# Row block 0's norm factor made first at four seams, the bias table's copy moved, an adaLN row loaded one place earlier, queries transposed ahead of keys

## The chip, the cores and the metric

The kernel runs on one core of a Trainium2 chip. Its engines work side by side and wait for each other through semaphores: TensorE (PE; matmuls and transposes), VectorE (DVE), ScalarE (ACT), GpSimd (POOL, unused here) and SyncE (SP, which issues nearly all DMAs). The metric is the device time of one execution in microseconds (us); below is the median of three.

## The reference

Two transformer blocks follow each other on x, 256 rows of 2048 numbers in float32. Cut to what matters here:

```
h = rms_norm(x, g_pre_mix) * (1 + scale_m) + shift_m        # adaLN: silu(c) @ w_ada + b_ada
z = h @ w_in;  o = [latent attention, gated linear attention] @ w_out
x = x + gate_m * rms_norm(o, g_post_mix)                     # "o"
h = rms_norm(x, g_pre_ffn) * (1 + scale_f) + shift_f         # "f1"
x = x + gate_f * rms_norm((silu(h @ w_gate) * (h @ w_up)) @ w_down, g_post_ffn)   # "y1"
# second block: no adaLN
x = x + rms_norm_2(mix(sparse attention + relative bias, pool) @ w_mix_out, ln_mix_post)   # "mix"
x = x + rms_norm_2(cross_attention(x, mem) @ w_xo, ln_x_post)                              # "xo"
x = x + rms_norm_2((silu(h @ w_gate) * (h @ w_up)) @ w_down, ln_ffn_post)                  # "y2"
```

In the gated linear attention the queries are multiplied by exp(cumulated decay), the keys by its inverse, and both are transposed for the scores. The sparse attention adds to its scores a bias that depends on the distance of query and key; the kernel writes a table of it to memory (rel_scratch) and reads it back shifted row by row (REL).

## The kernel before, in words

The 256 rows are two blocks of 128 (RB = 2, "row 0" and "row 1" below). A float32 product is made of three matmuls of rounded parts: a weight slab of 1 MB (raw) is rounded by ScalarE to wh, VectorE makes the rest wl = raw - wh, and PE adds wh x high, wl x high and wh x low. The lines that do this are 696 and 1096 (ACT), 2278 (DVE, a helper for all two-tensor operations) and 1461 to 1463 and 1867 to 1869 (PE).

Every engine's program is written by hand in one order, and each waits for semaphores. The weights come through a ring of four slots: SP issues the load of slab number r when the slab number r - 4 has been used up (its wl is made, or its row is added up, which counts slab_done). Slabs are used in the order in which they are loaded; there are two buffers of wh and wl.

The first feed-forward block works on 11 chunks of 512 hidden columns in two loops. In the first loop (4 passes) a pass also loads four rows of w_ada (adaLN's gate_f), which VectorE adds up into ACC (line 2295); in the second loop (5 passes) the saved matmuls of a seven-product scheme are used on two groups a pass instead of one. In both, VectorE makes sums and differences of gate and up weights (TB, line 2808 on) for the next products. A pass ends with the down part, four slabs, whose results VectorE adds to ROWB. Around the loop's end ScalarE only rounds slabs (hi).

At a seam, the end of a layer, the output of the layer (ROWB or PSUM banks) is squared and summed by row (ACT, psq), the sum of the parts is reduced (DVE, line 2407), rooted (ACT) and inverted (DVE, line 2331) for both rows at once; "weighing" multiplies by the post gain G (DVE, weigh and weigh_last); x_add (line 2432) puts factor x weighed output on X, 512 columns of a row at a time; then PE transposes X for the next layer (lines 1404 and 1416). At the f1 seam X is squared and normed once more, into ROWB, before the transposes.

The table's copy is one DMA of 3 MB on ScalarE's own DMA queue (q10 in the profile; SP's is q1), line 1029: 16 rows of 384 numbers, each written 128 times.

Of the kernel before, what the change touches and what calls it, by code (L numbers as in the profile page):

```python
# [18 lines left out]
ACT = mybir.ActivationFunctionType  # L19
# [3 lines left out]
P = 128  # L23
# [199 lines left out]
POST = ["o", "y1", "mix", "xo", "y2"]  # L223

# [20 lines left out]
def build(nc, A, out):  # L245
    ctx = ExitStack()
    with ctx:
# [203 lines left out]
        def _(sp):  # L451
# [98 lines left out]
            def ffn(gate, up, down, extra):  # L550
# [134 lines left out]
        def _(act):  # L685
# [31 lines left out]

            def post_square(name, c, ready=None):

                m = 4 * RB * POST.index(name) + RB * c  # L720
                for r in range(RB):
                    ready(r)
                    if m + r >= 4:
                        act.wait_ge(S("part_sq"), m + r - 3)
                    junk = JUNK2 if name == "o" else JUNK
                    f(junk[:, 512 * ((m + r) % 4):512 * ((m + r) % 4) + 512], ROWB[:, r, 512 * c:512 * c + 512], ACT.Square,
                      "part_sq", accum_out=psq[:, POST.index(name), r, c:c + 1])

            def post_root(name):

                j = NORMS.index(name)
                act.wait_ge(S("squared"), RB * j + RB)
                f(nstat[:, j, 1, :], nstat[:, j, 0, :], ACT.Sqrt, "rooted", scale=1.0 / D, bias=eps[:, 0:1])
# [137 lines left out]
            def qk_out():  # L871

                for k in range(4):
                    act.wait_ge(S("qk_turned"), k + 1)
# [127 lines left out]
            def last_squared(name, layer, done):  # L1002

                m, c = 4 * RB * POST.index(name) + RB * 3, CHUNK0[layer] + 3
                for r in range(RB):
                    act.wait_ge(slab_used, done) if r else act.wait_ge(S("last_row"), POST.index(name) + 1)
# [20 lines left out]
            chunk_left("o")  # L1027
            act.wait_ge(S("rel_row"), 2)
            act.dma_start(rel_d, relrow[:, :].unsqueeze(1).broadcast_to([NH, P, REL_W])).then_inc(S("rel_out"), 16)

            def ffn(k, pre, after, more, gain=None):

                if k == 0:
                    j = NORMS.index(pre)
                    for r in range(RB):
                        for c in range(4):
                            act.wait_ge(S("x_added"), 4 * r + c + 1)
                            if c + r:
                                act.wait_ge(S("x_sq"), 4 * r + c)
                            f(JUNK2[:, 512 * c:512 * c + 512], X[:, r, 512 * c:512 * c + 512], ACT.Square, "x_sq",  # L1040
                              accum_out=xsq[:, r, c:c + 1])
                            if (r, c) in ((1, 0), (1, 3)):
                                act.wait_ge(S("squared"), RB * j + r + (c == 3))
                                part = slice(0, 1) if c == 0 else slice(1, 2)
                                f(nstat[:, j, 1, part], nstat[:, j, 0, part], ACT.Sqrt, "row_rooted" if c == 0 else "rooted",
                                  scale=1.0 / D, bias=eps[:, 0:1])
# [336 lines left out]
        def _(pe):  # L1383
            st = Slabs()

            def turn(name, src, ready, groups=None, after=None):

                ready()
                for b in groups or range(TURN_N[name]):
# [8 lines left out]
                    if after and b == 0:  # L1398

                        for r in range(RB):  # L1400
                            pe.wait_ge(S("x_added"), added(after, 0, r + 1))
# [403 lines left out]
            def ffn(k, pre):  # L1805
# [33 lines left out]
                def down(j, ht=(HTh, HTl)):  # L1839
                    pe.wait_ge(S("hid_lo"), j * 2 + (b0 + 2))  # L1840
                    for n in range(4):
# [17 lines left out]
                        if n == 2:  # L1859
                            ada_skip()  # L1860
# [412 lines left out]
        def _(dve):  # L2273
# [137 lines left out]

            def add_chunk(name, c):

                dve.wait_ge(S("weighed"), 4 * RB * POST.index(name) + RB * (c + 1))
                for r in range(RB):
                    x_add(NORMS.index(name), r, c)

            def added_turn_lo(post, name, gain, between, left=lambda: None):

                add_chunk(post, 0)  # L2420
                add_chunk(post, 1)
# [294 lines left out]
            for c in range(4):  # L2716
                for s in range(4):
# [5 lines left out]
                    if c and s == 2:  # L2723
                        weigh("o", c - 1)
            weigh_last("o", "wout", 0)
            post_inv("o", lambda: weigh_last("o", "wout", 1))
            dve.wait_ge(S("weighed"), 4 * RB)
            j, n = NORMS.index("o"), NORMS.index("f1")
            for c in range(4):
                x_add(j, 0, c)  # L2730
            x_add(j, 1, 0)
            mod_fin(3)
            dve.wait_ge(S("x_sq"), 4)
            dve.tensor_reduce(nstat[:, n, 0, 0:1], xsq[:, 0, :], AX.X, ALU.add).then_inc(S("squared"), 1)
# [3 lines left out]
            dve.wait_ge(S("row_rooted"), 1)  # L2738
            dve.reciprocal(nstat[:, n, 2, 0:1], nstat[:, n, 1, 0:1]).then_inc(S("row_inv"), 1)
            dve.wait_ge(S("row_inv"), 1)  # L2740
            dve.wait_ge(S("x_added"), 4 * RB)
            dve.tensor_scalar(ROWB[:, 0, :], X[:, 0, :], nstat[:, n, 2, 0:1], None, ALU.mult).then_inc(S("normed"), 1)
            dve.wait_ge(S("x_sq"), 4 * RB)
            dve.tensor_reduce(nstat[:, n, 0, 1:2], xsq[:, 1, :], AX.X, ALU.add).then_inc(S("squared"), 1)
# [8 lines left out]
            def ffn(k, pre, gain, shift, more):  # L2753
# [185 lines left out]
                def add(n, j, used, ends=False):  # L2939
# [5 lines left out]
                    for r in range(RB):  # L2945
# [50 lines left out]
                for n in range(4):  # L2996
# [7 lines left out]
                    add(n, FN - 1, last, n == 3)  # L3004
                weigh(y_name, 2, (0,))
                post_inv(y_name, lambda: weigh(y_name, 2, (1,)))
# [202 lines left out]
            weigh_last("mix", "mix", 0)  # L3209
            post_inv("mix", lambda: weigh_last("mix", "mix", 1))  # L3210
# [40 lines left out]
            weigh_last("xo", "xo", 0)  # L3251
            post_inv("xo", lambda: weigh_last("xo", "xo", 1))
# [28 lines left out]
```

## Time and profile before

| what | us |
| --- | --- |
| median of 3 runs (2634.54 to 2641.06) | 2636.43 |
| the profiled execution | 2637.83 |
| its span, first to last instruction | 2636.0 |
| PE busy | 2554.2 |
| DVE busy | 2048.3 |
| ACT busy | 1286.6 |

The mean granted clock of PE is 0.986 of full speed. The profile's time is one execution, a little above the median. A wait in the trace is put down to what ended last before the waiting instruction; a wait that matters is one of PE, since PE is busy nearly all the time. Where PE's clock is granted at 0.50 it runs at 1.2 instead of 2.4 GHz.

### The profile page before, as it was taken

The page shows a single profiled execution, that of the slowest core. Times are in us where ns is not written, and L with a number is a line of the kernel's source. Part 1 is how long each engine was busy: PE and PEld are TensorE (multiplying, and loading weights), DVE is VectorE, ACT ScalarE, POOL GpSimd, SP SyncE. Part 2 cuts the span into 40 slices and gives each one's busy share as a digit, 9 for nine tenths or more (in the row PEclk, how much of TensorE's full clock was granted, in tenths as well). Part 3 has the DMA queues.
Part 4 walks back from the last instruction along what each step waited for, and adds up shares of the span by engine and source line. Part 5 has one row for each costly group of instructions (what it writes and reads, how often), then busy time and mean ns, then how long its engine had stood idle before and what let it go on. Part 6 is the DMA issues. An engine that isn't in the chain of part 4 may idle for free.

```text
span 2636.0 us, 32160 instructions
## 1 busy us (share of the span) xinstructions
PE 2554.2 (97%) x12009; PEld 2113.2 (80%) x12009; DVE 2048.3 (78%) x2173; ACT 1286.6 (49%) x1442; POOL 0.2 (0%) x4
## 2 busy tenths in 40 slices
PE   5999999899999999999999999999999999999998
PEld 4788778788887888887998888887888888888886
DVE  7878788888888888887446666565688888888886
ACT  5235464454444445444445545444655555455554
POOL 0000000000000000000000000000000000000000
PEclk8999999999999999999999999999999999999999
DMA  9979879977776656654854444555455666566563
GB/s 331 364 274 327 323 272 342 237 280 255 248 251 211 198 191 193 200 197 142 241 169 151 146 149 156 174 194 175 160 174 194 195 200 194 191 197 200 191 194 142
DMA packets 268176, 568.24 MB, mean 216 GB/s; under 512 B 9890, under 2 KB 46624, under 8 KB 258737
## 3 DMA queue, kind: packets, MB, share of 16 engines
q1 hardware_dynamic: 266018, 563.83, 63.7%
q10 hardware_dynamic: 2064, 3.15, 1.1%
q8 instruction: 62, 1.02, 0.2%
q14 instruction: 32, 0.25, 0.0%
HBM read 561.69 MB, written 5.24 MB: 215 GB/s over the span
## 4 chain that ended last, share of the span: by engine, by line
PE 81%; DVE 6%; ACT 2%; issue 2%; DMA 1%; DVEq 0%; ACTq 0%
PE bank L1461 15%; PE bank L1463 15%; PE bank L1462 15%; PE bank L1867 9%; PE bank L1869 9%; PE bank L1868 9%; DVE wl L2278 3%; DVE TB L2278 1%; DMA raw<-in_w_ffn_up 1%; ACT wh L696 1%; PE bank L1416 1%; PE bank L2098 1%; PE bank L1835 1%; ACT wh L1096 1%; PE bank L2046 1%
## 5 line engine op out<-in xcount | busy, mean ns | idle before, releaser
L2278 DVE TENSOR_TENSOR wl<-raw,wh 128x2048 fp32r<-128x2048 f32 (+4 forms) x506 | 982.9, 1948 | 387.3 <-ACT wh L696 367.6
L696 ACT ACTIVATE wh<-raw 128x2048 fp32r<-128x2048 f32 (+4 forms) x362 | 678.7, 1875 | 933.8 <-PE bank L1463 679.0
L1461 PE MATMUL bank<-wh,XTh 128*128 128x512 f32 (+4 forms) x1368 | 531.3, 388 | 13.3 <-DVE wl L2278 13.1
L1463 PE MATMUL bank<-wh,XTl 128*128 128x512 f32 (+4 forms) x1368 | 521.7, 381 | 0.0
L1462 PE MATMUL bank<-wl,XTh 128*128 128x512 f32 (+4 forms) x1368 | 520.5, 380 | 0.0
L1867 PE MATMUL bank<-wh,XTh 128*128 128x512 f32 x920 | 363.9, 395 | 5.8 <-DVE wl L2278 4.7
L1869 PE MATMUL bank<-wh,XTl 128*128 128x512 f32 x920 | 358.6, 390 | 0.0
L1868 PE MATMUL bank<-wl,XTh 128*128 128x512 f32 x920 | 358.5, 390 | 0.0
L1461 PEld LDWEIGHTS bank<-wh,XTh 128*128 128x128 f32 x1368 | 259.5, 190 | 62.6 <-issue 15.1
L1463 PEld LDWEIGHTS bank<-wh,XTl 128*128 128x128 f32 x1368 | 258.9, 189 | 43.2
L1462 PEld LDWEIGHTS bank<-wl,XTh 128*128 128x128 f32 x1368 | 259.5, 190 | 40.6 <-issue 0.5
L1461 PE MATMUL bank<-wh,HTh 128*128 128x512 f32 x640 | 249.9, 391 | 0.0
L1463 PE MATMUL bank<-wh,HTl 128*128 128x512 f32 x640 | 249.0, 389 | 0.0
L1462 PE MATMUL bank<-wl,HTh 128*128 128x512 f32 x640 | 249.0, 389 | 0.0
L1867 PEld LDWEIGHTS bank<-wh,XTh 128*128 128x128 f32 x920 | 172.6, 188 | 53.9 <-DVE wl L2278 19.3
L1869 PEld LDWEIGHTS bank<-wh,XTl 128*128 128x128 f32 x920 | 172.7, 188 | 36.6
L1868 PEld LDWEIGHTS bank<-wl,XTh 128*128 128x128 f32 x920 | 172.8, 188 | 33.9
L1096 ACT ACTIVATE wh<-raw 128x1024 fp32r<-128x1024 f32 x144 | 148.3, 1055 | 74.5 <-PE bank L1869 74.5
L1096 ACT ACTIVATE wh<-TB 128x1024 fp32r<-128x1024 f32 x108 | 110.6, 1055 | 138.8 <-PE bank L1869 137.5
L2278 DVE TENSOR_TENSOR ROWB<-ROWB,bank 128x512 f32<-128x512 f32 x176 | 113.0, 684 | 56.7 <-PE bank L1463 54.3
L1461 PEld LDWEIGHTS bank<-wh,HTh 128*128 128x128 f32 x640 | 120.1, 188 | 25.3 <-issue 0.5
L1462 PEld LDWEIGHTS bank<-wl,HTh 128*128 128x128 f32 x640 | 120.1, 188 | 25.3 <-issue 0.5
(364 smaller groups left out, 2921.7 us busy)
## 6 DMA issues: line engine op xcount, KB each, us to landing
raw<-in_w_ada SPq DMA_DIRECT2D x96, 1024.0 KB, 6.1
raw<-in_w_in SPq DMA_DIRECT2D x48, 1024.0 KB, 5.2
raw<-in_w_ffn_gate SPq DMA_DIRECT2D x44, 1024.0 KB, 5.2
raw<-in_w_ffn_up SPq DMA_DIRECT2D x44, 1024.0 KB, 5.2
raw<-in_w_ffn_down SPq DMA_DIRECT2D x44, 1024.0 KB, 5.0
raw<-in_w_gate SPq DMA_DIRECT2D x44, 1024.0 KB, 5.1
raw<-in_w_up SPq DMA_DIRECT2D x44, 1024.0 KB, 5.2
raw<-in_w_down SPq DMA_DIRECT2D x44, 1024.0 KB, 5.0
```

The lines of the kernel that those rows point to most:

```text
L696: act.activation(wh[:, st.lin % 2, 0:width], raw[:, st.raw % 4, 0:width], ACT.Copy).then_inc(hi_made, 1)
L1096: ins = act.activation(wh[:, st.lin % 2, 1024 * half:1024 * half + 1024], src, ACT.Copy)
L1416: mm = pe.transpose(PB[turn_bank(name, b)][:, SEQ * k + P * r:SEQ * k + P * r + P], src(r, 2 * b + k), ident)
L1461: pe.matmul(out_, hi_t[:, k, rows], w[0][:, q, :], start=first and q == 0, stop=False)
L1462: pe.matmul(out_, hi_t[:, k, rows], w[1][:, q, :], start=False, stop=False)
L1463: mm = pe.matmul(out_, lo_t[:, k, rows], w[0][:, q, :], start=False, stop=last and q == n - 1)
L1835: mm = pe.transpose(PB[4 + b][:, SEQ * q + P * r:SEQ * q + P * r + P], HROW[:, r, P * (2 * b + q):P * (2 * b + q) + P], ident)
L1867: pe.matmul(PB[bank][:, :], xh(q), w_[0][:, cols], start=first and q == 0, stop=False, skip_group_check=True)
L1868: pe.matmul(PB[bank][:, :], xh(q), w_[1][:, cols], start=False, stop=False, skip_group_check=True)
L1869: mm = pe.matmul(PB[bank][:, :], xl(q), w_[0][:, cols], start=False, stop=True, skip_group_check=True)
L2046: pe.matmul(PB[2 + u % 2][:, 0:2 * nk].rearrange("p (b n) -> p b n", b=2), QT(i, par, r), KT2(g, nk), start=True, stop=True).then_inc(S("n ...
L2278: return dve.tensor_tensor(out_, a, b, op)
```

## The change

At the seams o to f1, y1, mix and xo row 0 gets its own sum, root and inverse (post_sum, row_root, row_inv), and VectorE adds row 0's first two chunks to X before it makes row 1's factor. ScalarE's root of row 0 stands ahead of row 1's square. PE's wait for row 1's first transposes counts the adds in their new order. At f1 the eight squares of 512 columns become five, three of them of 1024 columns. In the gated linear attention the queries' transposes come first and wait for the queries alone. In the first loop of the feed-forward block the fourth row of w_ada is loaded after the second down slab instead of the third, and added up accordingly. The copy of the bias table is issued by ScalarE between the two loops, and no more at the o seam.

```diff
@@ SP, part_down of the feed-forward block
-                        if n == 2:
+                        if n == 1:
                             ada_row(3)
@@ ACT
+            def row_root(name):
+                j = NORMS.index(name)
+                act.wait_ge(S("squared"), RB * j + 1)
+                f(nstat[:, j, 1, 0:1], nstat[:, j, 0, 0:1], ACT.Sqrt, "row_rooted", scale=1.0 / D, bias=eps[:, 0:1])
@@ ACT, last_squared (and the same in post_square for y1)
                 for r in range(RB):
+                    if r:
+                        row_root(name)
                     act.wait_ge(slab_used, done) if r else act.wait_ge(S("last_row"), POST.index(name) + 1)
@@ ACT, after post_root("o")
-            chunk_left("o")
-            act.wait_ge(S("rel_row"), 2)
-            act.dma_start(rel_d, relrow[:, :].unsqueeze(1).broadcast_to([NH, P, REL_W])).then_inc(S("rel_out"), 16)
@@ ACT, the feed-forward block's loops
                         for m in range(5):
-                            if m == 3:
+                            if m == 2:
                                 skip(per == 16)
                             hi()
+                    if per == 16:
+                        act.wait_ge(S("rel_row"), 2)
+                        act.dma_start(rel_d, relrow[:, :].unsqueeze(1).broadcast_to([NH, P, REL_W])).then_inc(S("rel_out"), 16)
@@ PE, qk_turn
-                pe.wait_ge(S("decayed"), 2 * RB)
+                pe.wait_ge(S("decayed"), RB)
...
-                for b in range(4):
+                for b in (0, 2, 1, 3):
+                    if b == 1:
+                        pe.wait_ge(S("decayed"), 2 * RB)
@@ DVE
+            def post_rows(name, weigh_row, before_row1=lambda: None):
+                j, m = NORMS.index(name), 4 * RB * POST.index(name)
+                post_sum(name, 0)
+                weigh_row(0)
+                row_inv(name, 0)
+                before_row1()
+                dve.wait_ge(S("weighed"), m + RB * 2)
+                x_add(j, 0, 0)
+                post_sum(name, 1)
+                x_add(j, 0, 1)
+                weigh_row(1)
+                row_inv(name, 1)
@@ DVE, the first loop
                         lo()
+                        if per == 16:
+                            ada(3, i * 4)
                         add(0, i, st.lins(-1))
                         lo()
-                        if per == 16:
-                            ada(3, i * 4)
                         add(1, i, st.lins(-1))
@@ DVE, mix (xo in the same way; y1 with add(3) of row 1 as before_row1)
-            weigh_last("mix", "mix", 0)
-            post_inv("mix", lambda: weigh_last("mix", "mix", 1))
+            post_rows("mix", lambda r: weigh_last("mix", "mix", r))
```

On ScalarE at the o seam, before the change, the copy (rel_scratch<-relrow) stands between the roots of o and the squares of X:

```order
L689 ACTIVATE JUNK_92,psq<-bank 128x512 [waits part_sq,last_row]
L689 ACTIVATE JUNK_92,psq<-bank 128x512 [waits part_sq,slab_used]
L689 ACTIVATE nstat<-nstat,eps 128x2 [waits squared]
L1015 ACTIVATE rooted<-eps 128x1 [waits weighed]
L1029 DMA rel_scratch<-relrow 2048x1x384 [waits rel_row]
L689 ACTIVATE JUNK_92,xsq<-X 128x512 [waits x_added]
```

After the change it stands behind the first loop's branch, ahead of the second loop's first rounding (wh<-raw):

```order
L700 REGISTER_ALU [waits slab_landed1]
L701 ACTIVATE wh<-raw 128x2048 [waits slab_used]
L1167 REGISTER_ALU
L1167 COMPARE_AND_BRANCH
L1176 DMA rel_scratch<-relrow 2048x1x384 [waits rel_row]
L1167 UNCONDITIONAL_BRANCH
L1167 ISA
L700 ISA [waits slab_landed2]
```

The copy moved by one part of the program, from before the feed-forward block into the middle of it. On VectorE in the first loop's down part, before the change (ACC<-raw adds up the w_ada row, ROWB<-ROWB,bank adds a down result):

```order
L2278 TENSOR_TENSOR wl<-raw,wh 128x2048 [waits hi_made]
L2943 ISA [waits slab_used]
L2278 TENSOR_TENSOR ROWB<-ROWB,bank 128x512 [waits y_added]
L2278 TENSOR_TENSOR ROWB<-ROWB,bank 128x512
L2282 REGISTER_ALU
L2278 TENSOR_TENSOR wl<-raw,wh 128x2048 [waits hi_made]
L2290 REGISTER_ALU
L2292 REGISTER_ALU [waits slab_landed3]
L2295 ISA [waits slab_done]
L2295 SCALAR_TENSOR_TENSOR ACC<-raw,cT,ACC 128x2048
L2943 REGISTER_ALU [waits slab_used]
```

and after it:

```order
L2296 TENSOR_TENSOR wl<-raw,wh 128x2048 [waits hi_made]
L2308 REGISTER_ALU
L2310 REGISTER_ALU [waits slab_landed2]
L2313 ISA [waits slab_done]
L2313 SCALAR_TENSOR_TENSOR ACC<-raw,cT,ACC 128x2048
L2998 ISA [waits slab_used]
L2296 TENSOR_TENSOR ROWB<-ROWB,bank 128x512 [waits y_added]
L2296 TENSOR_TENSOR ROWB<-ROWB,bank 128x512
L2300 REGISTER_ALU
L2296 TENSOR_TENSOR wl<-raw,wh 128x2048 [waits hi_made]
L2998 REGISTER_ALU [waits slab_used]
```

The add into ACC moved ahead of the first ROWB adds and of one wl. On VectorE at the mix seam, before the change:

```order
L2278 TENSOR_TENSOR ROWB<-bank,G 128x512 [waits part_sq]
L2407 TENSOR_REDUCE nstat<-psq 128x2 [waits part_sq]
L2278 TENSOR_TENSOR ROWB<-bank,G 128x512 [waits part_sq]
L2331 RECIPROCAL nstat<-nstat 128x2 [waits rooted]
L2432 SCALAR_TENSOR_TENSOR X<-ROWB,nstat,X 128x512 [waits weighed,rooted_inv]
L2432 SCALAR_TENSOR_TENSOR X<-ROWB,nstat,X 128x512
L2432 SCALAR_TENSOR_TENSOR X<-ROWB,nstat,X 128x512 [waits weighed]
```

and after it:

```order
L2434 TENSOR_REDUCE nstat<-psq 128x1 [waits part_sq]
L2296 TENSOR_TENSOR ROWB<-bank,G 128x512 [waits part_sq]
L2441 RECIPROCAL nstat<-nstat 128x1 [waits row_rooted]
L2482 SCALAR_TENSOR_TENSOR X<-ROWB,nstat,X 128x512 [waits weighed,row_inv]
L2434 TENSOR_REDUCE nstat<-psq 128x1 [waits part_sq]
L2482 SCALAR_TENSOR_TENSOR X<-ROWB,nstat,X 128x512
L2296 TENSOR_TENSOR ROWB<-bank,G 128x512 [waits part_sq]
L2445 RECIPROCAL nstat<-nstat 128x1 [waits rooted]
L2482 SCALAR_TENSOR_TENSOR X<-ROWB,nstat,X 128x512 [waits rooted_inv]
L2482 SCALAR_TENSOR_TENSOR X<-ROWB,nstat,X 128x512
```

The reduction and the inverse are made once for each row, and row 0's two adds moved ahead of row 1's weighing.

## Rows read from the trace of the kernel before

**Rows 1.** Page, part 1: busy us (share of the span) and instructions by engine.

```profile
PE 2554.2 (97%) x12009; PEld 2113.2 (80%) x12009; DVE 2048.3 (78%) x2173; ACT 1286.6 (49%) x1442; POOL 0.2 (0%) x4
```

**Rows 2.** Waits of PE, whole span: us in total, times, longest us.

```profile
PE bank L1404 <- DVE X L2432: 8.5, 3, 3.4
PE bank L1416 <- DVE ROWB L2751: 7.0, 1, 7.0
```

**Rows 3.** Waits of PE, first loop, and its timeline (start us, us; idle before).

```profile
PE bank L1867 <- DVE wl L2278: 4.1, 4, 1.4
...
684.40 0.50 PE L1867 MATMUL bank<-wh,XTh 128*128 128x512 f32 x1 [1.44 <-DVE wl L2278]
...
817.28 0.50 PE L1867 MATMUL bank<-wh,XTh 128*128 128x512 f32 x1 [0.80 <-DVE wl L2278]
```

**Rows 4.** Timeline of VectorE, end of the second pass of the first loop.

```profile
666.79 1.29 DVE L2278 TENSOR_TENSOR ROWB<-ROWB,bank 128x512 f32<-128x512 f32 x2 [1.30 <-PE bank L1463]
668.64 2.29 DVE L2278 TENSOR_TENSOR wl<-raw,wh 128x2048 fp32r<-128x2048 f32 x1 [0.56 <-ACT wh L696]
671.06 2.35 DVE L2295 SCALAR_TENSOR_TENSOR ACC<-raw,cT,ACC 128x2048 f32<-128x2048 f32 x1
...
679.72 1.23 DVE L2278 TENSOR_TENSOR TB<-raw 128x1024 f32<-128x1024 f32 x1 [2.91 <-DMA raw<-in_w_ffn_up]
...
682.06 2.29 DVE L2278 TENSOR_TENSOR wl<-raw,wh 128x2048 fp32r<-128x2048 f32 x1
```

**Rows 5.** Timeline of VectorE and PE, f1 seam; PE by stretch (us, busy, clock, DMA).

```profile
488.82 0.16 DVE L2407 TENSOR_REDUCE nstat<-psq 128x2 f32<-128x8 f32 x1 [1.84 <-ACT JUNK L689]
...
489.69 3.40 DVE L2432 SCALAR_TENSOR_TENSOR X<-ROWB,nstat,X 128x512 f32<-128x512 f32 x5
...
498.46 3.65 PE L1416 MATMUL bank<-CON,ROWB 128*128 128x128 f32 x16 [7.00 <-DVE ROWB L2751]
...
498.00:501.80 3.80, 3.34 (x16) 0.50 0.88 97
```

**Rows 6.** Timeline of PE at the mix seam and of ScalarE at the xo seam.

```profile
1843.75 1.94 PE L1416 MATMUL bank<-CON,X 128*128 128x128 f32 x8 [0.76 <-DVE X L2432]
...
1904.12 0.60 ACT L689 ACTIVATE JUNK<-bank 128x512 f32<-128x512 f32 x1 [0.70 <-PE bank L1463]
```

**Rows 7.** Timeline of PE, transposes of queries and keys.

```profile
229.32 1.96 PE L1621 MATMUL bank<-CON,Z 128*128 128x128 f32 x16 [2.04 <-DVE Z L2278]
```

**Rows 8.** Table copy: issues, landings (KB, us), packets 492.5 to 523; last row GB/s.

```profile
489.70 0.67 ACTq L1029 DMA_DIRECT2D rel_scratch<-relrow  x1
...
rel_scratch<-relrow ACTq DMA_DIRECT2D x1, 3072.0 KB, 34.2
...
q10 hardware_dynamic: 1924, 2.96, 87.4%
...
509.59 0.37 SPq L465 DMA_DIRECT2D raw<-in_w_ffn_up  x1
...
raw<-in_w_ffn_up SPq DMA_DIRECT2D x1, 1024.0 KB, 18.4
...
raw<-in_w_ffn_up SPq DMA_DIRECT2D x4, 1024.0 KB, 5.2
...
523.00:533.00 10.00, 10.00 (x44) 1.00 1.05 394
```

**Rows 9.** Timelines of ScalarE, SP, VectorE and PE where the second loop begins.

```profile
811.08 1.92 ACT L696 ACTIVATE wh<-raw 128x2048 fp32r<-128x2048 f32 x1 [3.52 <-PE bank L1463]
...
817.39 0.37 SPq L465 DMA_DIRECT2D raw<-in_w_ffn_gate  x1
...
822.92 0.37 SPq L465 DMA_DIRECT2D raw<-in_w_ffn_up  x1
...
828.82 1.22 DVE L2278 TENSOR_TENSOR TB<-raw 128x1024 f32<-128x1024 f32 x1
...
831.45 0.39 PE L1867 MATMUL bank<-wh,XTh 128*128 128x512 f32 x1
```

More of the change, by code:

```diff
@@ L223 @@
 POST = ["o", "y1", "mix", "xo", "y2"]
+F1_SQUARES = ((0, 0, 2), (0, 2, 2), (1, 0, 1), (1, 1, 1), (1, 2, 2))
+ROW_FIRST = ["o", "f1", "y1", "mix", "xo"]
 CHUNKS = [("xkv", 2), ("zin", ZN), ("uq", 3), ("uv", 2), ("wout", 4), ("zin2", 2 * Z2N), ("mix", 4), ("xq", 1), ("xo", 4)]
@@ L721, in post_square @@
                 for r in range(RB):
+                    if r and c == 3 and name in ROW_FIRST:
+                        row_root(name)
                     ready(r)
@@ L732, in post_root @@
                 act.wait_ge(S("squared"), RB * j + RB)
-                f(nstat[:, j, 1, :], nstat[:, j, 0, :], ACT.Sqrt, "rooted", scale=1.0 / D, bias=eps[:, 0:1])
+                rows = slice(1 if name in ROW_FIRST else 0, RB)
+                f(nstat[:, j, 1, rows], nstat[:, j, 0, rows], ACT.Sqrt, "rooted", scale=1.0 / D, bias=eps[:, 0:1])
             def norm_rows(name, src, dst, blocks=1):
@@ L871, in qk_out @@
             def qk_out():
-                for k in range(4):
-                    act.wait_ge(S("qk_turned"), k + 1)
+                for n, k in enumerate((0, 2, 1, 3)):
+                    act.wait_ge(S("qk_turned"), n + 1)
                     dst = (qdT, kiT)[k % 2]
@@ L1034, in ffn @@
                     j = NORMS.index(pre)
[L1035 to L1046, printed above, removed]
+                    for m, (r, c, n) in enumerate(F1_SQUARES):
+                        act.wait_ge(S("x_added"), 4 * r + c + n)
+                        if m:
+                            act.wait_ge(S("x_sq"), m)
+                        f(JUNK2[:, 512 * c:512 * (c + n)], X[:, r, 512 * c:512 * (c + n)], ACT.Square, "x_sq",
+                          accum_out=xsq[:, r, c:c + 1])
+                        if (r, c) == (1, 1):
+                            row_root(pre)
+                    act.wait_ge(S("squared"), RB * j + RB)
+                    f(nstat[:, j, 1, 1:2], nstat[:, j, 0, 1:2], ACT.Sqrt, "rooted", scale=1.0 / D, bias=eps[:, 0:1])
+                    chunk_left("o")
                 turn_hi(pre, XTh, gain=gain, between=hi)
@@ L1400, in turn @@
                         for r in range(RB):
-                            pe.wait_ge(S("x_added"), added(after, 0, r + 1))
+                            pe.wait_ge(S("x_added"), added(after, 0, 2 * r + 1))
                             for d in range(2):
@@ L2410, in post_inv, with post_sum, row_inv @@
                 dve.wait_ge(S("rooted_inv"), j + 1)
+            def post_sum(name, r):
+                j, q = NORMS.index(name), POST.index(name)
+                dve.wait_ge(S("part_sq"), 4 * RB * q + RB * 3 + r + 1)
+                dve.tensor_reduce(nstat[:, j, 0, r:r + 1], psq[:, q, r, :], AX.X, ALU.add).then_inc(S("squared"), 1)
+            def row_inv(name, r):
+                j, n = NORMS.index(name), ROW_FIRST.index(name) + 1
+                if r == 0:
+                    dve.wait_ge(S("row_rooted"), n)
+                    dve.reciprocal(nstat[:, j, 2, 0:1], nstat[:, j, 1, 0:1]).then_inc(S("row_inv"), 1)
+                    dve.wait_ge(S("row_inv"), n)
+                else:
+                    dve.wait_ge(S("rooted"), j + 1)
+                    dve.reciprocal(nstat[:, j, 2, 1:2], nstat[:, j, 1, 1:2]).then_inc(S("rooted_inv"), 1)
+                    dve.wait_ge(S("rooted_inv"), j + 1)
+            def post_rows(name, weigh_row, before_row1=lambda: None):
[10 more added lines that the diff above has]
+                row_inv(name, 1)
             def add_chunk(name, c):
@@ L2724, in _ @@
                         weigh("o", c - 1)
+            j, n = NORMS.index("o"), NORMS.index("f1")
+            post_sum("o", 0)
             weigh_last("o", "wout", 0)
-            post_inv("o", lambda: weigh_last("o", "wout", 1))
+            row_inv("o", 0)
+            dve.wait_ge(S("weighed"), 3 * RB + 1)
+            x_add(j, 0, 0)
+            x_add(j, 0, 1)
+            post_sum("o", 1)
+            x_add(j, 0, 2)
+            weigh_last("o", "wout", 1)
+            row_inv("o", 1)
+            x_add(j, 0, 3)
             dve.wait_ge(S("weighed"), 4 * RB)
-            j, n = NORMS.index("o"), NORMS.index("f1")
-            for c in range(4):
-                x_add(j, 0, c)
             x_add(j, 1, 0)
-            mod_fin(3)
-            dve.wait_ge(S("x_sq"), 4)
-            dve.tensor_reduce(nstat[:, n, 0, 0:1], xsq[:, 0, :], AX.X, ALU.add).then_inc(S("squared"), 1)
             x_add(j, 1, 1)
@@ L2937, in hidden_lo, with add @@
                         tt(l, PB[4 + b][:, :], f32(h), ALU.subtract).then_inc(S("hid_lo"), 1)
-                def add(n, j, used, ends=False):
+                def add(n, j, used, ends=False, rows=range(RB)):
                     if not ends:
@@ L2944, in add @@
                     banks = ((6, 7), (0, 1), (6, 7), (2, 3))[n]
-                    for r in range(RB):
+                    for r in rows:
                         if ends:
@@ L3003, in ffn @@
                         weigh(y_name, n - 1)
-                    add(n, FN - 1, last, n == 3)
-                weigh(y_name, 2, (0,))
-                post_inv(y_name, lambda: weigh(y_name, 2, (1,)))
+                    add(n, FN - 1, last, n == 3, (0,) if n == 3 and k == 0 else range(RB))
+                if k == 0:
+                    weigh(y_name, 2, (0,))
+                    post_rows(y_name, lambda r: None if r else weigh(y_name, 2, (1,)), lambda: add(3, FN - 1, last, True, (1,)))
+                else:
+                    weigh(y_name, 2, (0,))
+                    post_inv(y_name, lambda: weigh(y_name, 2, (1,)))
             dve.wait_ge(S("mod_ready"), 10)
```

21 lines of the change are left out of this document (11 added, 10 removed).

## The prediction

> **What bounds the kernel now.** I read the page first: TensorE is busy for 2554.2 us of the 2636.0 us span [rows 1]. So only some 82 us, in which it waits, can be won back, and anything that makes it wait longer is paid in full. Then I read the waits of PE: the two seam waits that this change aims at are its waits for X (8.5 us in three seams) and for ROWB (7.0 us in one) [rows 2]. Then PE's waits inside the first loop of the first feed-forward block: four more, one at the end of each of its four passes, together 4.1 us, the second of them 1.44 us long and the last 0.80 [rows 3]. The reader is to see that all of these are small, and that the weights arrive by DMA just ahead of their use. So I looked last at the DMA views, at the table copy that the change moves.
>
> **The first loop: minus 4.1 us.** In the pass shown, VectorE's add of the w_ada row (671.06, 2.35 us) frees a slot of the weight ring; the w_ffn_up load that takes this slot lands for TB at 679.72, after 2.91 us of waiting; wl (682.06, 2.29 us) is late behind it, and PE stands 1.44 us until 684.40 [rows 3, 4]. The change makes the row the third load of the down part and its add comes before ROWB's first add. Now that slot is the one that the wl of 668.64 frees. Ahead of that wl VectorE idles 1.30 and 0.56 us, and the 2.35 us of the moved add fill this and push the wl back by 0.5 us, which its matmuls, one slab later, allow. So the load is issued at 668.64 + 2.29 + 0.5 = 671.4 instead of 673.4, and TB, the ROWB adds and the late wl behind it come 2.0 us earlier, more than the longest of the four gaps. All four go: -4.1 us. Bounds: 0 if the ROWB adds behind the moved add become the wait, -4.1 since there is no more.
>
> **The f1 seam: minus 1.2 us.** Before, VectorE idles 1.84 us until both row blocks' squares are summed (488.82), then runs its eight adds of X, 3.40 / 5 = 0.68 us each, and PE restarts at 498.46 [rows 5]. Now row block 0 has its own sum, root and factor, and its first two adds fall into that idle time. This takes 2 x 0.68 us off VectorE's chain and adds one more small reduction, 0.16 us: -1.2 us. The five coarser squares on ScalarE lie beside the adds. Bounds: 0 (ScalarE's extra root holds up the second square) to -1.84 (the whole idle time).
>
> **The mix, xo and y1 seams: minus 0.7 us.** At mix four adds stand between row block 1's sum and PE's second group of transposes (1843.75); now three do, since the first add of row 0 runs earlier: -0.68 us. Bounds 0 and -1.36. At xo ScalarE waits only 0.70 us for PE before row 1's square (1904.12) [rows 6], and the new root of row 0 stands in front of that square in its queue; the root needs VectorE's sum, which comes behind the weighing that runs until then. The square starts about 0.5 us later, which eats the add saved: 0, bounds -0.7 and +0.7. At y1 row block 1's last ROWB add, 0.68 us, now waits behind row 0's factor, and its square and factor follow it: 0, with the same bounds.
>
> **Queries turned first: minus 0.9 us.** PE stands 2.04 us for the keys' Z and then needs 1.96 us for 16 transposes [rows 7]. Eight of them, about 0.9 us, need only the queries, which are ready long before: -0.9 us. Bounds 0 and -0.98. ScalarE copies the four results in the new order beside later matmuls.
>
> **The table copy: plus 26 us.** Its issue leaves ScalarE's queue in the f1 seam, where the instruction hid behind the wait for X: 0. What matters is its transfer. Before, it is issued at 489.70 and lands 34.2 us later, at 523.9. From 492.5 to 523 all traffic is its own, 1924 packets on q10; q1, which brings every weight, has no row at all. Yet a w_ffn_up load was issued on q1 at 509.59; it landed 18.4 us later, at 528.0, 4.1 us after the copy. An ordinary load takes 5.2 us. After the copy 394 GB/s flow, so a 1 MB load behind another lands 2.7 us after it [rows 8]. I read from this that loads issued during the copy stand still until it is over. In its old place that was hidden: PE had the four slabs loaded earlier.
>
> The Trainium skill, "DMA: Bandwidth & Descriptors", section "Queues, rings and completion order", says otherwise: each DMA engine takes turns between the queues that have work, packet by packet. By that the load would have moved beside the copy; here the trace disagrees (no q1 packet in 30 us with a load queued). I keep the rule as a rival below.
>
> In its new place the copy is issued when ScalarE leaves the first loop, right after the wh that starts at 811.08, at 811.5 to 813. It then lands at 845.7 to 847.2. In that time the second loop asks for a new slab about every 6 us: a w_ffn_gate load is issued at 817.39 and a w_ffn_up load at 822.92; VectorE's TB at 828.82 needs both [rows 9]. Held back, they land at 846.5 + 4.1 + 2.7 = 853.3 (middle of the two), and that TB is in front of everything on VectorE's queue: the wl of the third sum, of the next slab's halves and of the slab after. PE, which before goes on at 831.45, 2.63 us after that TB, goes on at 853.3 + 2.6 = 855.9: +24.5 us. Nothing later gives it back, since PE has no waits to spare in that loop. The fourth gap's 0.80 us just ahead is lost in this stall, so only 3.3 of the 4.1 us count. And PE restarts from a long idle at 1.2 GHz: at the f1 seam it worked 3.34 us at a granted clock of 0.50 after 7 us of idling [rows 5], half of which, 1.7 us, is the price. Total 24.5 + 0.8 + 1.7 = +27.0 against the other terms. Bounds: 0 (all hidden) and +30 (the w_ffn_gate load issued at 810.49 is caught too, 2.7 us more).
>
> **Sum.** -4.1 - 1.2 - 0.7 - 0.9 + 27.0 = +20.1 us. The profiled execution took 2637.83 us, 1.83 us more than its span; that gives 2657.9. The median of the runs is 1.40 us below the profiled one, so 2656.5, rounded to 2657.
>
> **Rivals.**
> 1. The loads share the DMA engines with the copy packet by packet. For: the skill's rule above. Against: [rows 8]. 1924 packets on 16 engines in 30.5 us is 0.25 us each; a load's 32 packets per engine would take 32 x (0.25 + 2.7 / 32) = 10.7 us. The load of 817.39 lands near 830, that of 822.92 behind it near 841: a stall of 12 us instead of 24.5, the sum +7.6, 2644.
> 2. The copy is hidden: loads issued before it and the ring of four slabs carry the second loop over, as they did in the old place. For: ScalarE is idle there, and the loop's DMAs leave engine time over. Against: the two loads that TB needs are issued after the copy and are needed 11.4 and 5.9 us later, against 31 us of copy [rows 9]. Then only the gains count: -6.9 us, 2629.5. This is the case on the other side; what decides is whether the load of 822.92 lands before 828.8.
> 3. The change to the loop doesn't do what I say (the moved ACC add delays ROWB and wl instead): the gaps stay, and the forecast becomes 2660. It lies in the forecast's own range.
>
> **How the numbers follow.** Forecast 0.75 (rival 3 included, own range 2651 to 2663), rival 1 0.12, rival 2 0.13. A measurement can tell 0.3%, 7.9 us, from no change: bounds 2628.5 and 2644.3. Slower: 0.75 and half of rival 1, 0.81. Rival 2's 2629.5 lies just inside the lower bound, so a third of it is faster: 0.04; the rest, 0.15, is no change. The range takes rival 1's upper part in: 2641 to 2664.
>
> **What would show it.** Right: in the profile after, the copy's issue right behind the first loop; for some 30 us only q10 moves; VectorE waits some 20 to 25 us for DMA raw<-in_w_ffn_up at one TB; PE has one gap of that size near 825 us and 1.2 GHz behind it; the four gaps of the first loop gone; the f1 gap at about 5.8 instead of 7.0 us. Wrong: q1 packets in the same microseconds as the copy, no PE gap above 5 us after the first loop, or a total below 2641.

## The result, and the profile after

The changed kernel takes 2651.13 us in the median of five runs (2649.08 to 2653.53), the kernel before, on the same chip, 2641.06 (2634.54 to 2643.05). The ratio, worked out from all the runs, is 1.0046, with a 95% interval of 1.0035 to 1.0057; the medians alone give 1.0038. It is slower, and the copy is why, but by some 10 to 12 us, not 20. The profiled execution has a span of 2647.2 us, 11.2 more than before.

PE's timeline after, the waits that answer to [rows 2, 3, 5, 6, 7] (start us, us; in brackets the idle time before and what ended it):

```profile
228.86 1.09 PE L1639 MATMUL bank<-CON,Z 128*128 128x128 f32 x8 [1.18 <-DVE Z L2296]
...
496.17 3.65 PE L1432 MATMUL bank<-CON,ROWB 128*128 128x128 f32 x16 [5.46 <-DVE ROWB L2806]
...
520.62 0.47 PE L1477 MATMUL bank<-wh,XTh 128*128 128x512 f32 x1 [0.90 <-DVE wl L2296]
...
679.24 0.39 PE L1885 MATMUL bank<-wh,XTh 128*128 128x512 f32 x1
...
809.30 0.39 PE L1885 MATMUL bank<-wh,XTh 128*128 128x512 f32 x1
...
843.01 0.80 PE L1885 MATMUL bank<-wh,XTh 128*128 128x512 f32 x1 [19.75 <-DVE wl L2296]
...
1245.65 0.63 PE L1420 MATMUL bank<-CON,X 128*128 128x128 f32 x4 [2.64 <-DVE X L2482]
```

The gap in front of the key transposes is 1.18 us, not 2.04; that of the f1 seam 5.46, not 7.00. The rows of 679.24 and 809.30, where the second and the fourth pass of the first loop had their gap, have no idle time ahead of them: all four gaps are gone. Then, 14 us into the second loop (823.26), PE stands 19.75 us. That is the one large new loss.

What it waits for, on ScalarE's and SP's queues and on VectorE, which answers to [rows 9]:

```profile
804.21 0.67 ACTq L1176 DMA_DIRECT2D rel_scratch<-relrow x1
...
808.46 0.37 SPq L470 DMA_DIRECT2D raw<-in_w_ffn_gate  x1
...
818.39 2.35 DVE L2296 TENSOR_TENSOR wl<-raw,wh 128x1024 fp32r<-128x1024 f32 x2
840.59 1.23 DVE L2296 TENSOR_TENSOR TB<-raw 128x1024 f32<-128x1024 f32 x1 [19.85 <-DMA raw<-in_w_ffn_up]
```

The copy is issued at 804.21, the w_ffn_gate load at 808.46, and the w_ffn_up load 5.8 us later. VectorE is free for TB at 820.74 and gets its data at 840.59. The queues of that time, in windows of 812 to 822 and then 824 to 836 us (packets, MB, share of 16 engines' time; q1 has no row in the first), and the landing of the w_ffn_gate load:

```profile
q10 hardware_dynamic: 633, 0.97, 87.3%
...
q10 hardware_dynamic: 708, 1.09, 72.0%
q1 hardware_dynamic: 711, 1.42, 30.5%
...
raw<-in_w_ffn_gate SPq DMA_DIRECT2D x1, 1024.0 KB, 24.6
```

Here is what I had not seen. For some 13.7 us after its issue the load gets nothing, as in [rows 8]. But from about 822.2 on, with half of the copy still to come, q1 moves packet for packet with q10. The load is in at 833.06, the one behind it at 840.5.

Behind the gap PE runs at 1.2 GHz for nearly 4 us. These are stretches from 843, 845 and 847 us; the seventh figure (behind POOL's) is the granted clock:

```profile
843.00:845.00 2.00, 1.99 (x5) 1.62 (x6) 2.00 (x2) 0.00 (x0) 0.00 (x0) 0.50 0.00 0
845.00:847.00 2.00, 2.00 (x7) 1.59 (x6) 1.97 (x3) 1.02 (x1) 0.00 (x0) 0.54 0.37 49
847.00:849.00 2.00, 2.00 (x11) 1.64 (x9) 1.69 (x2) 0.89 (x1) 0.00 (x0) 1.00 0.91 318
```

### The profile page after: what moved, and what is told of

It reads as the page before. It is cut to its first block, busy times and chain, and to the rows that moved or that the text cites. A ratio compares the mean times of both kernels' runs of the same rounds, so it can differ in the third digit from the quotient of the medians.

```text
span 2647.2 us, 32159 instructions
## 1 busy us (share of the span) xinstructions
PE 2552.9 (96%) x12009; PEld 2113.2 (80%) x12009; DVE 2049.1 (77%) x2181; ACT 1285.5 (49%) x1440; POOL 0.2 (0%) x4
## 3 DMA queue, kind: packets, MB, share of 16 engines
q10 hardware_dynamic: 2064, 3.15, 0.9%
## 4 chain that ended last, share of the span: by engine, by line
PE 81%; DVE 5%; ACT 2%; issue 2%; DMA 2%; DVEq 0%; ACTq 0%
PE bank L1477 15%; PE bank L1479 15%; PE bank L1478 15%; PE bank L1885 9%; PE bank L1887 9%; PE bank L1886 9%; DVE wl L2296 2%; DMA raw<-in_w_ffn_up 1%; ACT wh L701 1%; DVE TB L2296 1%; PE bank L2116 1%; PE bank L1853 1%; PE bank L1432 1%; ACT wh L1108 1%; PE bank L2064 1%
## 5 line engine op out<-in xcount | busy, mean ns | idle before, releaser
L1477 PEld LDWEIGHTS bank<-wh,XTh 128*128 128x128 f32 x1368 | 259.8, 190 | 62.8 <-issue 13.7
L2296 DVE TENSOR_TENSOR wl<-TB,wh 128x1024 fp32r<-128x1024 f32 x108 | 128.8, 1220 | 17.3 <-ACT wh L1108 16.8
```

Source lines behind the costliest of these rows:

```text
L1477: pe.matmul(out_, hi_t[:, k, rows], w[0][:, q, :], start=first and q == 0, stop=False)
L2296: return dve.tensor_tensor(out_, a, b, op)
```

## The experiments

Two theories stood against each other. **S**, the prediction's: a load issued during the copy stands still until the copy is over. **T**, from the trace after: it stands still for about 13.7 us and then takes turns with the copy. All ratios are to the kernel before, run on the same chip.

**1. The copy back at its old place, the other edits kept.**

```diff
             post_root("o")
+            act.wait_ge(S("rel_row"), 2)
+            act.dma_start(rel_d, relrow[:, :].unsqueeze(1).broadcast_to([NH, P, REL_W])).then_inc(S("rel_out"), 16)
...
                     if per == 16:
-                        act.wait_ge(S("rel_row"), 2)
-                        act.dma_start(rel_d, relrow[:, :].unsqueeze(1).broadcast_to([NH, P, REL_W])).then_inc(S("rel_out"), 16)
```

> The changed kernel with the table copy issued from its old place in the f1 seam; the other edits stay. In this and the next three texts theory S is the prediction's: a load issued while the copy runs stands still until the copy is over. Theory T: such a load gets its first packet some 13 us after its issue, whatever is left of the copy, and from then on shares the DMA engines with it. Both put the loss on the copy's new place, so both expect the gap of 19.75 us to go, with the 1.2 us of slow clock behind it, and the gains to stay: 0.996 to 0.997 of the kernel before, about 2630 us, that is, faster than both kernels. Rival: the other edits bring nothing in the end or the gap has another cause; then the ratio stays at 1.000 to 1.005.

Measured: 0.9965 (0.9953 to 0.9977), 2628.01 us. PE's waits for wl in the matmuls of the feed-forward loops, whole span, in the kernel before, the one after and this one (us in total, times, longest us):

```profile
PE bank L1867 <- DVE wl L2278: 4.7, 7, 1.4
...
PE bank L1885 <- DVE wl L2296: 20.0, 2, 19.8
...
PE bank L1883 <- DVE wl L2294: 0.4, 2, 0.2
```

PE has no gap behind the first loop, and the four gaps stay away. So the loss is the copy's place, and the other edits are worth about 9 us. This version beats both kernels.

**2. The copy at the end of the f1 seam.** As the first, with the issue behind `chunk_left("o")`, 6 us later.

> The changed kernel with the copy issued behind the f1 seam's last root and chunk signal on ScalarE, about 5.7 us later than in the kernel before relative to the matmuls around it; the other edits stay. The w_ffn_up load issued near 507.3 us is needed about 526.5 us. S: the copy ends near 530, the load lands near 533.5, PE gets a new gap of about 7 us there, ratio about 0.9995. T: first packet near 521, then shared with the copy until about 530, landed near 531: a gap of about 4 us, ratio about 0.998. Rival: the 30 us of copy are hidden there as before, no gap over 1 us at 520 to 540, ratio as with the copy at its old place (0.9965).

Measured: 0.9981 (0.9972 to 0.9990). PE's timeline has the one longer wait that T asks for (0.60 us in the kernel after, and 4 expected); the windows of 508 to 520 and 523 to 529 us show the same two phases, with the load issued at 507.94:

```profile
535.35 0.50 PE L1475 MATMUL bank<-wh,XTh 128*128 128x512 f32 x1 [2.90 <-DVE wl L2294]
```

```profile
q10 hardware_dynamic: 757, 1.16, 86.6%
...
q10 hardware_dynamic: 346, 0.53, 70.8%
q1 hardware_dynamic: 348, 0.71, 30.6%
```

By the medians it is 4.2 us slower than with the copy at its old place (2632.16 against 2628.01), and 2.3 of these are the longer wait (the rest was not traced). So even that stretch hides the copy only just, and the load waited for the standstill and then for turns, not for the end of the copy and a full transfer.

**3. Only the copy moved, in the kernel before.**

```diff
             chunk_left("o")
-            act.wait_ge(S("rel_row"), 2)
-            act.dma_start(rel_d, relrow[:, :].unsqueeze(1).broadcast_to([NH, P, REL_W])).then_inc(S("rel_out"), 16)
...
+                    if per == 16:
+                        act.wait_ge(S("rel_row"), 2)
+                        act.dma_start(rel_d, relrow[:, :].unsqueeze(1).broadcast_to([NH, P, REL_W])).then_inc(S("rel_out"), 16)
```

> The kernel before with this one edit alone: the table copy is issued behind the first loop of the feed-forward block. S and T: a gap of about 20 us in PE behind the loop and about 1.2 us of slow clock, less the 0.4 us of two small gaps near there, so about 1.0075 to 1.008 of the kernel before (20 to 21 us). Rival: the copy is hidden here, and the gap comes of it together with the moved w_ada row; then the ratio is 1.000 to 1.002.

Measured: 1.0073 (1.0059 to 1.0087), with a gap of 19.03 us. The edit does it alone. The load here is issued at 819.36 and gets its first packet after 833 us.

```profile
852.57 0.79 PE L1869 MATMUL bank<-wh,XTh 128*128 128x512 f32 x1 [19.03 <-DVE wl L2280]
```

**4. A quarter of the copy, by heads.** Heads 0 to 11 from the old place, 12 to 15 behind the loop.

```diff
             post_root("o")
+            act.dma_start(rel_d[0:12], relrow[0:12, :].unsqueeze(1).broadcast_to([12, P, REL_W])).then_inc(S("rel_out"), 16)
...
                     if per == 16:
-                        act.dma_start(rel_d, relrow[:, :].unsqueeze(1).broadcast_to([NH, P, REL_W])).then_inc(S("rel_out"), 16)
+                        act.dma_start(rel_d[12:16], relrow[12:16, :].unsqueeze(1).broadcast_to([4, P, REL_W])).then_inc(S("rel_out"), 16)
```

> The changed kernel with the copy cut in two: 12 of the 16 heads from the old place, 4 heads (512 of 2048 packets, 32 on each engine, about 8 us of copy) behind the first loop. S: the quarter is over near 814 to 815 us, so the load issued at 808.46 lands near 818 and the next (814.24) by 820, when it is needed: gap 0 to 1 us, ratio about 0.997. T with a fixed lag of 13 us: the first load's first packet still comes at 822, it lands at 825, the next at 828: gap about 7 us, ratio about 0.9995. A stall that goes with the bytes copied would be a quarter of 19.75, 5 us. The first small part of the copy in the f1 seam (three quarters) should cost nothing.

Measured: 1.0046 (1.0032 to 1.0060), all that the whole copy costs. Every theory missed. The last phase of the copy, 829 to 838 us, and PE's gap:

```profile
q10 hardware_dynamic: 136, 0.21, 18.1%
q1 hardware_dynamic: 135, 0.27, 7.7%
```

```profile
842.68 0.79 PE L1887 MATMUL bank<-wh,XTh 128*128 128x512 f32 x1 [19.01 <-DVE wl L2298]
```

Its 516 packets (512 with data and 4 small ones) last from 807 until shortly before 840 us, as all 2064 did, 15 in a microsecond at the end instead of 59, beside as many of the loads. So they run on about four engines of the 16, 129 packets on each. A load needs all 16, so it ends when the slowest does. The first load behind the copy, issued at 808.87, shows it; the window is 810 to 814 us:

```profile
q1 hardware_dynamic: 392, 0.78, 57.9%
q10 hardware_dynamic: 63, 0.10, 21.6%
```

A load has 32 packets on each engine, 384 on twelve, and about that many are through by 814. So the twelve engines that the copy does not use serve the load at once: the standstill belongs to the single DMA engine, not to the queue.

The Trainium skill, "DMA: Bandwidth & Descriptors", section "Why a DMA increments its semaphore by 16 and not by 1", says that a DMA is spread over the largest number of engines, up to 16, that divides the slowest dimension that isn't 1 on both sides of the copy: four for four heads. The trace agrees (516 packets, 15 in a microsecond).

**5. A quarter of the copy, by rows.** The same bytes: rows 96 to 127 of every head behind the loop, the rest from the old place.

```diff
             post_root("o")
+            act.dma_start(rel_d[:, 0:96, :], relrow[:, :].unsqueeze(1).broadcast_to([NH, 96, REL_W])).then_inc(S("rel_out"), 16)
...
                     if per == 16:
-                        act.dma_start(rel_d, relrow[:, :].unsqueeze(1).broadcast_to([NH, P, REL_W])).then_inc(S("rel_out"), 16)
+                        act.dma_start(rel_d[:, 96:128, :], relrow[:, :].unsqueeze(1).broadcast_to([NH, 32, REL_W])).then_inc(S("rel_out"), 16)
```

> The changed kernel with the copy cut the other way: 96 of the 128 rows of all 16 heads from the old place, 32 rows of all heads (512 packets, the same bytes as the 4 heads of the run before) behind the first loop. Theory H, after that run: each head goes over one DMA engine of its own, 0.25 us a packet, and a load is done when the slowest of the 16 engines is; so what counts is the packets of one engine, here 32 or 8 us. A load waits on an engine for the packets queued ahead of it (about 54 of them, 13.7 us, where that many are left). Then the copy is over near 815.5, the load of 808.46 lands near 818.5, the next near 820.5: PE's gap 0 to 1 us, ratio 0.9965 to 0.997. Rival L: the lag of 13.7 us is fixed, however few packets are left: first packet at 822, gap about 7 us, ratio 0.999. Rival B: any copy of these bytes costs what the 4 heads cost: gap 19 us, ratio 1.0046.

Measured: 0.9968 (0.9956 to 0.9980). No gap; TB waits 0.15 us:

```profile
823.82 1.23 DVE L2298 TENSOR_TENSOR TB<-raw 128x1024 f32<-128x1024 f32 x1 [0.15 <-DMA raw<-in_w_ffn_up]
```

The windows of 812 to 816 and 817 to 822 us:

```profile
q10 hardware_dynamic: 255, 0.39, 88.1%
...
q1 hardware_dynamic: 913, 1.81, 98.2%
```

The load of 811.38 has packets from 816 us on, 5 us behind its issue, when the copy runs out (its last packets lie between 816.5 and 817). So the lag does not last its 13.7 us whatever is left of the copy: it ends at the latest with the copy.

**6. Half of the copy, by rows.** As the fifth, with rows 64 to 127 behind the loop.

> As the run before, with 64 of the 128 rows of all heads behind the first loop: 64 packets, 16 us, on each engine. H: over near 823, the load of 808.46 then goes at full speed and lands near 826, the next near 828.5, needed at 820.7: a gap of 7 to 8 us, ratio about 0.9995. The same number comes of a fixed lag; a loss in proportion to the bytes would be half of 19.75, 10 us, 1.0003.

Measured: 1.0008 (0.9999 to 1.0018), a gap of 8.25 us, just above the 7 to 8 expected; the ratio is above the 0.9995 that was to go with it. A fixed lag asks for the same gap, so this run does not tell the two apart:

```profile
832.23 0.80 PE L1887 MATMUL bank<-wh,XTh 128*128 128x512 f32 x1 [8.25 <-DVE wl L2298]
```

So 32 rows cost nothing, 64 cost 8.25 us, 128 cost 19.75.

**7. One head.** Head 15 behind the loop, the others from the old place.

> The changed kernel with 15 heads of the copy from the old place and a single head (128 packets of 1.5 KB, 192 KB, a sixteenth of the bytes) behind the first loop. H: one DMA engine is busy with it for 32 us, every load issued in that time waits for its share on that engine, so the loss is nearly that of the whole copy: a gap of 18 to 20 us, ratio 1.004 to 1.005. Rival: a head is spread over the engines, 8 packets each, 2 us: no gap, ratio 0.9965.

Measured: 0.9962 (0.9948 to 0.9975): the rival, not H. The window of 809 to 816 us shows all of it: 144 packets, 128 with data and 16 small ones (one for each engine, as the four heads had 4), done in 7 us.

```profile
q10 hardware_dynamic: 144, 0.20, 54.9%
q1 hardware_dynamic: 428, 0.84, 36.8%
```

"A head is an engine" was wrong; the trace agrees with the rule of the Trainium skill under 4. With one head the slowest dimension that isn't 1 is the 128 rows, so the copy is spread over 16 engines.

**8. Only the w_ada row moved, in the kernel before.**

```diff
-                        if n == 2:
+                        if n == 1:
                             ada_row(3)
...
+                        if per == 16:
+                            ada(3, i * 4)
                         add(0, i, st.lins(-1))
```

> The kernel before with this one edit alone: the w_ada row is the third load of the down part and its add stands before ROWB's first add. By the prediction the four gaps at the ends of the first loop's passes go, 4.1 us. By the passes in the profile after (65.02 us each against 66.97, 66.55 and 66.33) a gap costs about 0.45 us more than its own row says, in the restart: 5.7 us, ratio 0.9978 to 0.9985. Rival: the move alone changes nothing (the gaps go only with another edit): 1.000.

Measured: 0.9981 (0.9972 to 0.9990), some 4 to 5 us. PE has none of the four gaps, and its passes take 65.07 us:

```profile
683.36 0.39 PE L1867 MATMUL bank<-wh,XTh 128*128 128x512 f32 x1
...
813.49 0.39 PE L1867 MATMUL bank<-wh,XTh 128*128 128x512 f32 x1
```

**9. The copy twice**, the second time into a scratch tensor that nothing reads.

```diff
                         act.dma_start(rel_d, relrow[:, :].unsqueeze(1).broadcast_to([NH, P, REL_W])).then_inc(S("rel_out"), 16)
+                        act.dma_start(rel_d2, relrow[:, :].unsqueeze(1).broadcast_to([NH, P, REL_W])).then_inc(S("rel_out"), 16)
```

> The changed kernel with the copy made twice behind the first loop, the second time into a scratch tensor of its own that nothing reads: 256 packets on each DMA engine. T: the load of 808.46 still gets its first packet about 13.7 us after its issue, at 822, and from then on loads and copy move some 58 packets a us each until the copies are over near 875; a load then takes 9 us where the loop asks for one about every 5.7 us, so the sixth comes some 28 us late: PE loses 25 to 31 us in several gaps, the first of 21 us, ratio 1.007 to 1.009. S: no load moves until the copies are over near 869, one gap of 50 to 55 us, ratio 1.016 to 1.018.

Measured: 1.0079 (1.0063 to 1.0096), inside T's range; S is out. The windows of 824 to 848 us, and of 851 to 859, show turns and then a second standstill, of a load that was issued at 846.94, when q1 was running empty, and gets its first packet near 860.8:

```profile
q10 hardware_dynamic: 1437, 2.18, 71.6%
q1 hardware_dynamic: 1429, 2.86, 30.7%
...
q10 hardware_dynamic: 507, 0.78, 87.7%
```

The shape of the loss was not T's. The second issue holds ScalarE's queue for 13.3 us, the next wh is late behind it, and PE loses its time in three gaps, 24.2 us together, not first 21 us at one place. Since T has no such hold, its number is in part luck:

```profile
805.77 13.32 ACTq L1178 DMA_DIRECT2D rel_scratch<-relrow  x1
```

```profile
823.65 0.79 PE L1887 MATMUL bank<-wh,XTh 128*128 128x512 f32 x1 [7.88 <-DVE wl L2298]
...
844.70 0.79 PE L1887 MATMUL bank<-wh,XTh 128*128 128x512 f32 x1 [11.11 <-DVE wl L2298]
...
875.77 0.79 PE L1887 MATMUL bank<-wh,XTh 128*128 128x512 f32 x1 [5.25 <-DVE wl L2298]
```

**10. Packets of half the size.**

```diff
-                        act.dma_start(rel_d, relrow[:, :].unsqueeze(1).broadcast_to([NH, P, REL_W])).then_inc(S("rel_out"), 16)
+                        act.dma_start(rel_d[:, :, 0:192], relrow[:, 0:192].unsqueeze(1).broadcast_to([NH, P, 192])).then_inc(S("rel_out"), 16)
+                        act.dma_start(rel_d[:, :, 192:384], relrow[:, 192:384].unsqueeze(1).broadcast_to([NH, P, 192])).then_inc(S("rel_out"), 16)
```

> The changed kernel with the copy cut into two DMAs of half the row each: 768 B packets, 256 on each engine instead of 128, the same bytes. Let p be the time between two of its packets on one engine (0.253 us for 1.5 KB). If a load waits for a number of packets ahead of it, its lag is about 54 p; if for a number of bytes, about 108 p. With p = 0.25 us (a cost per packet) the whole copy lasts 64 us, and the loss is that of the doubled copy, 25 to 31 us, ratio 1.007 to 1.009; with p = 0.13 us (a cost per byte) the copy lasts 32 us as before, and the lag is 7 us by packets, 13.7 us by bytes: ratio 1.002 to 1.003, or 1.0045.

Measured: 1.0015 (1.0006 to 1.0025). The windows of 811 to 821 and 824 to 836 us:

```profile
q10 hardware_dynamic: 1200, 0.92, 77.1%
...
q1 hardware_dynamic: 1317, 2.63, 56.4%
q10 hardware_dynamic: 1312, 1.00, 47.8%
```

A packet costs by its bytes: 16 x 10 / 1200 = 0.133 us. The load issued at 809.81 has its first packets between 821.5 and 822.5 (most engines begin near 823), a lag of some 12 us, in which an engine moves 90 copy packets, not 54: what stands ahead is closer to a number of bytes than of packets. It may as well be a time, cut short when the copy ends: the copy moves about as many bytes in a microsecond with either packet (97 and 92 GB/s), so this run can't tell bytes from microseconds. PE's gap is 9.68 us:

```profile
836.20 0.79 PE L1886 MATMUL bank<-wh,XTh 128*128 128x512 f32 x1 [9.68 <-DVE wl L2297]
```

The loss is below both numbers expected (the interval reaches the lower one), since in the second phase the loads now move 110 packets a microsecond, not 59: they take turns by packets, and a short packet takes less of a turn. (The issues of the two halves cost PE a further wait of 1.60 us.)

## Why the prediction was right in sign and too high

**The copy: plus 20.9 us instead of 27.0.** The step that failed is "loads issued during the copy stand still until it is over". The forecast named its own sign of being wrong, "q1 packets in the same microseconds as the copy", and from 822.2 us on the profile after shows just that. [rows 8] could not tell the rule from a standstill of 13.7 us: that load, issued at 509.59, would have got its first packet at 523.3, just as the copy ended. "No q1 packet in 30 us with a load queued" was read too strongly, since a load was queued in only the last 13.4 of these. I read a rule out of a coincidence. Rival 1, turns packet by packet, was half right: from 822.2 us on the trace shows them, before that it shows none. With the lag in, the sum comes near: 808.46 + 13.7 = 822.2, then 32 packets an engine at 16 / 59 = 0.27 us each, 8.7 us, give 830.9 for the load that landed at 833.06. Place, waiting instruction and its successors were as forecast. From the seam behind the loop to that of y1 the shift against before goes from -7.98 us (809.30 against 817.28) to +12.94 (PE's wait begins at 1243.01 against 1230.07): 20.9 us, of which 19.75 are the gap and the rest slow clock. The forecast had 24.5 for the stall, 1.7 for the clock, and 0.8 for a fourth gap lost in the stall, which is counted here with the first loop.

**Luck.** By the spans the shift is +11.2 us: 8.9 below the forecast's +20.1 and only 3.6 above rival 1's +7.6. The measured 2651 lies just inside the forecast's own range (2651 to 2663) because the kernel before took 2641.06 here, 4.6 us more than the 2636.43 that the forecast started from; the stated range (2641 to 2664) took in a part of rival 1.

**The first loop: minus 5.7 instead of minus 4.1.** All four gaps went, alone (experiment 8) as with the rest. The mechanism was right: in the second pass the w_ffn_up load is issued at 667.84, as the wl of 665.53 ends, and TB behind it waits 0.30 us instead of 2.91.

```profile
673.10 1.23 DVE L2296 TENSOR_TENSOR TB<-raw 128x1024 f32<-128x1024 f32 x1 [0.30 <-DMA raw<-in_w_ffn_up]
```

The term was short, because a gap costs PE more than the row's idle time. From 684.40 to 817.28 [rows 3] two passes take 132.88 us, after the change, from 679.24 to 809.30, 130.06: 2.82 us for two gaps that read 1.02 and 0.80. So a gap costs 0.5 us more than it reads. The rows around the third one, in the kernel before, show part of it:

```profile
749.32 0.39 PE L1462 MATMUL bank<-wl,HTh 128*128 128x512 f32 x1
749.55 0.39 PE L1463 MATMUL bank<-wh,HTl 128*128 128x512 f32 x1
750.95 0.50 PE L1867 MATMUL bank<-wh,XTh 128*128 128x512 f32 x1 [1.02 <-DVE wl L2278]
751.29 0.40 PE L1868 MATMUL bank<-wl,XTh 128*128 128x512 f32 x1
```

Matmuls start 0.23 us apart though each takes 0.39, so a gap also loses an overlap of 0.16 us; and the second one behind the gap starts 0.34 us after the first. That makes 0.27 us; the rest was not traced.

**The f1 seam: minus 1.6, forecast minus 1.2.** The gap is 5.46 us, forecast 5.8. Ahead of the seam the kernel after is 0.75 us early (its last group of matmuls there begins at 487.08 instead of 487.83), two slabs behind it 2.32 (PE's wait begins at 519.72 instead of 522.04): 1.57 us gained. The gap alone is 1.54 us shorter, and the 0.81 us in front of 509.70, a wait of before, went with it; some 0.8 us were lost again, since PE's clock is at 0.50 until about 502 us in both kernels, from 498.46 before and from 496.17 after.

**Queries first: minus 0.9, as forecast.** Beside the shorter gap, eight transposes (1.09 us) follow instead of 16; the shift grows by 0.9 us up to 303.81.

**y1, mix and xo: about 0, forecast minus 0.7.** The gaps did not do what was worked out: at mix they shrink by half of the 0.7 us (2.59 + 0.76 = 3.35 us before, 2.52 + 0.46 = 2.98 after; the second group's wait for X is gone, but the matmuls behind it wait 0.46 us for XTl), at y1 they grow (3.35 to 2.64 + 1.08 = 3.72), at xo they hardly change (3.36 to 3.23). The clock moves more: behind mix PE now keeps 2.4 GHz (granted 1.00; before, 0.50 from 1844 to 1846.8), and over the seam the shift falls by 1.44 us; at xo it is slow for longer (granted 0.50 for some 3.4 us before, some 6.8 after), and the shift grows by 1.05. Terms of half a microsecond are below that.

**The rest: minus 1.7 us from xo to the end, forecast 0.** 0.36 us are a shorter wait in y2 that I didn't trace. The rest lies behind PE's last wait, where the output is stored; the tail is as short in experiment 3 (2656.9 - 2648.43 = 8.5 us, against 9.9 before), which has none of the other edits, so it isn't theirs.

Sum: -0.5 (start) - 0.9 + 0.6 (a wait of 0.35 us in a projection) - 1.6 - 5.7 + 20.9 + 0 - 1.7 = +11.1, against 11.2 of the spans. Rivals 2 and 3 are out: rival 2 by the gap, rival 3 by experiment 8.

## What to carry to other kernels

A copy that nobody waits for is not free: price it by the time it holds the busiest DMA engine, and put it where the loads issued in that time are needed later than it ends. Cut such a copy so that every piece runs on all engines and is short (32 rows of all heads cost nothing where four whole heads cost 19 us). And when one row of a trace fits a rule, look for what else would have ended at the same moment.

## What the runs showed of the hardware

- A load issued while the whole copy (1.5 KB packets) ran on another queue got its first packet 12.2 to 13.9 us later, in the kernel before, the one after and experiments 2, 3 and 9, at points from the middle to the end of the copy; sooner only where the copy ended sooner (5). Experiment 10 points to bytes, or a time, rather than packets standing ahead; why that many was not tried.
- The copy, too, waited for what came before it. In the kernel after it is issued at 804.21 and has no packet until 807 us, while the load issued at 803.02 moves 391; in experiment 2, issued while no load runs, it has its first 1.3 us behind its issue.
- In the second phase a pair of one copy packet (1.5 KB) and one load packet (2 KB) takes an engine 0.27 us, hardly more than the copy packet alone (0.253).
- A DMA over four engines delays loads as much as one over 16 with as many packets on each engine (129): PE's gap is 19.01 against 19.75 us, with a quarter of the bytes.
- A second large issue right behind the first held ScalarE's queue for 13.32 us; the first took 0.67.
